# A two-layer transformer pair on one core: which operand stands still in the first two feed-forward products

## The chip, the cores and the metric

The kernel runs on one core of a Trainium2 chip. The metric is the device time of one execution in microseconds (us), taken as the median over several executions. Five engines work side by side and meet through semaphores: PE (TensorE, the matrix array; the profile lists its weight loads apart, as PEld), DVE (VectorE), ACT (ScalarE), POOL (GpSimd) and SP (SyncE), which here issues most of the transfers.

## What is computed

256 tokens of width 1024 pass through a first block (sparse attention, a short convolution and a mixture of experts) and then through a second block of two layers. All is float32. The change concerns the feed-forward that ends each of the two layers of the second block:

```python
def swiglu(h, w1, w3, w2):
    return (jax.nn.silu(h @ w1) * (h @ w3)) @ w2
...
    for layer in range(DEPTH_2):
...
        hn = modulate(rms_norm_2(h, norm_ffn_g[layer]), sh2, sc2)
        h = h + g2 * swiglu(hn, ffn_w1[layer], ffn_w3[layer], ffn_w2[layer])
    return rms_norm_2(h, final_g)
```

`w1` and `w3` are 1024 x 2816 and `w2` is 2816 x 1024 in each layer, so the feed-forward's weights are some 35 MB a layer.

## The kernel before

Up to about 1160 us the kernel works through the first block, most of it reading 190 pieces of 2 MB of expert weights. Then come the second block's attention layer, its feed-forward (layer 0, from about 1286 to 1471 us of the profiled execution), a short pooling mixer, the second feed-forward (layer 1, about 1495 to 1681 us) and the final norm.

**Number format.** A float32 value is split into a high part of type float32r and a low part, which is the rest, also float32r. A product of two such values is three matmuls: high x high, high x low, low x high. `high` (L877) and `low` (L880) are the helpers on DVE; `high_pieces` (L811) makes high parts of weights on ACT. The tokens lie turned, features on partitions: `hh` (tile mixT_parts) is the high part of the normed input and `hl` (tile hT_parts) its low part, each 8 blocks of 128 features x 256 tokens.

**Chunks.** The 2816 inner columns go by 11 chunks of 256 (`NF`, `FCH`), so there are 22 chunks in both layers. For one chunk PE's `ffn_step` (L2173 to 2213) does this:

- First two products, L2181, L2182 and L2186. For each half `f` of the 256 inner columns and for `j` = 0 (w1) and 1 (w3), 24 matmuls: 128 weight columns are stationary, the 256 tokens move. The result is turned as the tokens are: inner columns on partitions, tokens along the bank. A chunk has 96 such matmuls.
- Inner value. ACT takes silu of the w1 half (L830), DVE multiplies it by the w3 half (`hidden`, L1511), takes the high part (L878) and the low part (L881). That turned form is what the third product needs as its stationary operand.
- Third product, `down` (L2195 to 2197): 24 matmuls a chunk, 128 tokens of the inner value stationary, 512 columns of w2 moving. It adds up in four PSUM banks over all 11 chunks.

The first products of a chunk use two of four PSUM banks, alternating by chunk, so that chunk g+1's products need not wait for the readers of chunk g.

**What DVE and ACT do beside it.** While PE works on chunk g, ACT makes the high parts of chunk g+1's weights (L816: four pieces of 128 x 1024 for w1 and w3, two for w2), and DVE makes the low parts (`low13`, four pieces, and `low2`, one piece of 128 x 2048). In layer 0, DVE also works off the modulation weights of the next layer: `ada_blocks` (L1485, four blocks of 128 x 1024 a chunk, two from each of two transfers). Each engine runs its instructions in the order written; `ffn_step` on each engine sets that order. Loops (`Fori`) take two chunks a turn.

**Transfers.** SP loads w1 and w3 of chunk g (2 MB) when chunk g-2's first products are done (`f_h`), and w2 (1 MB) when its third product is done (`f_out`). Between them stand the loads of the modulation weights (L463), 1 MB each, which wait until DVE has used the half that they overwrite (`ad_used`).

**End of a layer.** `residual_ffn` (L1354) reads the four banks as they are finished (`f_out`, `y_first`): a piece of 128 x 1024 for the first 128 tokens, then two of 128 x 512. In layer 0's last chunk DVE does this after `low2` of layer 1's first chunk.

Of the kernel before, what the change touches and what calls it, by code (L numbers as in the profile page):

```python
# [8 lines left out]
F32R = mybir.dt.float32r  # L9
# [5 lines left out]
P = 128  # L15
# [95 lines left out]
def build(nc, A, out):  # L111
    with ExitStack() as ctx:
# [176 lines left out]
        def CB(n):  # L289
# [14 lines left out]
        cv_sq, cv_sum, cv_sd, cv_y, cv_mix = map(sem, ["cv_sq", "cv_sum", "cv_sd", "cv_y", "cv_mix"])  # L304
        blk_ready, hid_act, hidT_tr, hidT_ev, kc_mm, kc_n, kc_tr, kc_ready = map(
            sem, ["blk_ready", "hid_act", "hidT_tr", "hidT_ev", "kc_mm", "kc_n", "kc_tr",
                  "kc_ready"])
# [8 lines left out]
        lg_mm, lg_gx, lg_ex, lg_mask, lg_rank, xT_tr, xT_ev, ov_ready = map(  # L316
            sem, ["lg_mm", "lg_gx", "lg_ex", "lg_mask", "lg_rank", "xT_tr", "xT_ev", "ov_ready"])
# [9 lines left out]
        f_h, f_s, f_g, f_out, h_split, w_low, w13_split, w2_split = map(  # L327
            sem, ["f_h", "f_s", "f_g", "f_out", "h_split", "w_low", "w13_split", "w2_split"])
# [182 lines left out]
        def _(act):  # L511
# [44 lines left out]
            for h in range(NH):  # L556
# [21 lines left out]
                                 ACT.Silu).then_inc(hidT_ev, 1)  # L578
# [5 lines left out]
            nc.scalar.activation(sq.rearrange("p (f t) -> p f t", f=4), cT, ACT.Square).then_inc(cv_sq, 1)  # L584
            done(act, RW[2])
            for t in range(NT):
# [4 lines left out]
                                 bias=epsc).then_inc(cv_sd, 1)  # L591
# [14 lines left out]
            last.then_inc(cv_sd, 1)  # L606
# [211 lines left out]
            def ffn_step(l, c, i=None, more=True):  # L818
# [48 lines left out]
        def _(dve):  # L867
# [100 lines left out]
            def head_squares(n, kk):  # L968
# [20 lines left out]
            dve.wait_ge(kc_mm, 1)  # L989
# [11 lines left out]
               sd24[0:NC, 2:4].unsqueeze(2).to_broadcast([NC, 2, HD]), ALU.mult).then_inc(kc_n, 1)  # L1001
            split_w(RW[2], 280)
            kn = V("kn")
            dve.wait_ge(kc_tr, 1)
            ts(kcT[:, 0:NC], ps[:, 7, 256:256 + NC], kn[:, 0:1], None, ALU.mult).then_inc(kc_ready, 1)
# [509 lines left out]
            def ffn_step(l, c, i=None, more=True):  # L1515
# [9 lines left out]
                if more:  # L1525
                    low13(g + 1, i, (0, 1))
# [855 lines left out]
```

## Time and profile before

| what | value |
|---|---|
| executions, median | 1687.99 us (1687.84, 1687.99, 1694.84) |
| the profiled execution: span from first to last instruction | 1689.8 us |
| mean granted clock of TensorE over the span | 0.90 of full speed |
| PE busy | 1351.4 us (80%) |
| PE weight loads busy | 829.4 us (49%) |
| DVE busy | 625.3 us (37%) |
| ACT busy | 295.3 us (17%) |
| HBM traffic | 349 GB/s over the span |

The span is what the device measures of that one execution; its time is not given in another way, and it is 1.8 us above the median. An engine's busy time is a share over stages with different limits, so it says little by itself. A matmul's row gives its start and a modelled end; since matmuls overlap, the pace of a run of matmuls is read from start to start, not from their durations.

### The profile page before, as it was taken

To read this page: it belongs to the slowest core of one execution; us is meant where nothing else is said; L and a number is where in the kernel's file an instruction comes from. 1 tells how busy PE (TensorE), PEld (TensorE's weight loads), DVE (VectorE), ACT (ScalarE), POOL (GpSimd) and SP (SyncE) were. 2 spreads that over 40 slices of the span, in tenths; PEclk is the share of its full clock that TensorE was granted. 3 is DMA by queue.
4 is the path that set the end of the run, shared out by engine and by line. 5 is a ranking of instruction groups with operands and counts; after the bars stand their busy time and mean duration, and the time that the engine had idled before them with its cause. 6 is when DMAs were issued, how large, how long until landed. Compare 5 with 4: busy or idle time off the path is not lost.

```text
span 1689.8 us, 23534 instructions
## 1 busy us (share of the span) xinstructions
PE 1351.4 (80%) x9998; PEld 829.4 (49%) x9999; DVE 625.3 (37%) x1116; ACT 295.3 (17%) x565; POOL 5.0 (0%) x10
## 2 busy tenths in 40 slices
PE   6899997776667667766665677567999999999997
PEld 4797763322112212221221222123768999989997
DVE  2666453401110100110010101004668878775555
ACT  2015421000000000000000000001344343443433
POOL 1000000000000000000000000000000000000000
PEclk8999999988788878787887887888999999999999
DMA  9989979899999999999999999998306887635451
GB/s 402 361 335 420 428 297 403 372 432 431 432 431 432 431 432 431 432 431 432 431 432 431 432 431 432 431 431 366 150 1 241 338 335 293 271 138 193 180 198 51
DMA packets 48563, 590.08 MB, mean 349 GB/s; under 512 B 5580, under 2 KB 8044, under 8 KB 9848
## 3 DMA queue, kind: packets, MB, share of 16 engines
q1 hardware_dynamic: 44912, 583.91, 82.6%
q10 hardware_dynamic: 3592, 5.31, 1.0%
q8 instruction: 45, 0.74, 0.2%
q14 instruction: 14, 0.11, 0.0%
HBM read 586.58 MB, written 2.62 MB: 349 GB/s over the span
## 4 chain that ended last, share of the span: by engine, by line
DMA 50%; PE 41%; DVE 5%; ACT 2%; issue 1%; SPq 0%; DVEq 0%; ACTq 0%
DMA ring<-in_w 46%; PE ps L2186 5%; PE ps L2181 5%; PE ps L2182 5%; PE ps L1673 3%; PE ps L1983 3%; PE ps L2004 3%; PE ps L1864 2%; PE ps L2195 2%; PE ps L2197 2%; PE ps L2196 2%; DMA ring<-in_w_in 2%; DMA ring<-in_w_ada 2%; PE ps L1603 1%; PE ps L2135 1%
## 5 line engine op out<-in xcount | busy, mean ns | idle before, releaser
L1983 PE MATMUL ps<-ring,mixT 128*32 128x512 f32 x2016 | 296.6, 724 | 160.0 <-DMA ring<-in_w 158.5
L2004 PE MATMUL ps<-ring,arena 128*32 128x512 f32 x1024 | 176.3, 824 | 112.1 <-DMA ring<-in_w 103.2
L1983 PEld LDWEIGHTS ps<-ring,mixT 128*32 128x32 f32 x2016 | 61.4, 120 | 370.5 <-issue 192.1
L881 DVE TENSOR_TENSOR ring_parts<-ring,ring_parts 128x1024 fp32r<-128x1024 f32 (+3 forms) x119 | 189.6, 1625 | 71.8 <-ACT ring_parts L816 71.4
L1269 DVE TENSOR_TENSOR arena<-arena,ps 128x512 f32<-128x512 f32 x16 | 11.0, 687 | 486.0 <-PE ps L1983 486.0
L2181 PE MATMUL ps<-mixT_parts,ring_parts 128*128 128x256 f32 x704 | 169.6, 281 | 0.6 <-issue 0.3
L2182 PE MATMUL ps<-mixT_parts,ring_parts 128*128 128x256 f32 x704 | 169.4, 281 | 0.0
L704 ACT ACTIVATE arena<-ps 128x512 f32<-128x512 f32 x16 | 9.6, 597 | 819.3 <-PE ps L1983 819.3
L816 ACT ACTIVATE ring_parts<-ring 128x1024 fp32r<-128x1024 f32 x126 | 124.1, 1050 | 152.1 <-DMA ring<-in_f 151.9
L2004 PEld LDWEIGHTS ps<-ring,arena 128*32 128x32 f32 x1024 | 33.5, 131 | 235.7 <-DMA ring<-in_w 151.7
L2181 PEld LDWEIGHTS ps<-mixT_parts,ring_parts 128*128 128x128 f32 x704 | 133.2, 189 | 2.1 <-issue 0.7
L2182 PEld LDWEIGHTS ps<-mixT_parts,ring_parts 128*128 128x128 f32 x704 | 132.9, 189 | 0.7
L1276 DVE TENSOR_TENSOR arena<-ps,gB 128x1024 f32<-128x1024 f32 x16 | 19.6, 1224 | 256.2 <-PE ps L2004 256.2
L2186 PE MATMUL ps<-hT_parts,ring_parts 128*128 128x256 f32 x704 | 97.2, 281 | 0.3 <-DVE hT_parts L881 0.3
L2186 PEld LDWEIGHTS ps<-hT_parts,ring_parts 128*128 128x128 f32 x704 | 89.1, 189 | 0.7 <-DVE hT_parts L881 0.7
L1942 PEld LDWEIGHTS ps<-arena,xn 128*128 128x128 f32 x512 | 61.2, 199 | 21.0 <-issue 21.0
L2195 PE MATMUL ps<-ring_parts,arena_parts 128*128 128x512 f32 x176 | 68.6, 390 | 0.1
L2197 PE MATMUL ps<-ring_parts,arena_parts 128*128 128x512 f32 x176 | 68.5, 389 | 0.0
L2196 PE MATMUL ps<-ring_parts,arena_parts 128*128 128x512 f32 x176 | 68.5, 389 | 0.0
L1942 PE MATMUL ps<-arena,xn 128*128 128x128 f32 x512 | 64.2, 286 | 0.1
L2012 PE MATMUL ps<-arena 128*128 128x512 f32 x128 | 59.8, 611 | 1.3 <-DVE arena L1276 1.3
L1603 PE MATMUL ps<-ring,cond 128*32 128x128 f32 x1536 | 50.0, 292 | 7.0 <-DMA ring<-in_w_ada 6.9
(414 smaller groups left out, 1439.2 us busy)
## 6 DMA issues: line engine op xcount, KB each, us to landing
ring<-in_w SPq DMA_DIRECT2D x190, 2048.0 KB, 25.8
ring<-in_f SPq DMA_DIRECT2D x22, 2048.0 KB, 7.6
ring<-in_w_ada SPq DMA_DIRECT2D x12, 2048.0 KB, 14.9
ring<-in_ada_w SPq DMA_DIRECT2D x12, 2048.0 KB, 15.7
ring<-in_f SPq DMA_DIRECT2D x22, 1024.0 KB, 6.9
modrow<-in_adaT SPq DMA_DIRECT2D x12, 1024.0 KB, 8.9
arena<-in_adaT SPq DMA_DIRECT2D x12, 1024.0 KB, 9.5
ring<-in_w_in SPq DMA_DIRECT2D x5, 2048.0 KB, 18.0
```

The costliest lines, as they stand in the source:

```text
L816: nc.scalar.activation(out[:, cols].bitcast(F32R), v[:, cols], ACT.Copy).then_inc(signal, 1)
L881: return tt(out.bitcast(F32R), v, hi, ALU.subtract)
L1603: last = mm(ps[32 * j:32 * j + 32, bank + s // 4, (s % 4) * P:(s % 4 + 1) * P], cond[:, cset, k, :], w[:, k, j * P:(j + 1) * P], start=(k ...
L1942: last = mm(ps[:, 2 + k // 4, (k % 4) * P:(k % 4 + 1) * P], xn[:, t, k * P:(k + 1) * P], Ssel[:, t, :], start=(t == 0), stop=(t == NT - 1))
L1983: last = mm(ps[rows[u], j, :], XeT[:, 2 * m + k, rows[u]], w[:, u, k * FE:(k + 1) * FE], start=(m == 0 and k == 0), stop=(m == 3 and k == 1))
L2004: last = mm(ps[rows[u], m, :], heT[:, k, rows[u]], w[:, u, m * 512:(m + 1) * 512], start=(k == 0), stop=(k == FE // P - 1))
L2181: mm(o, wH[:, k, col], hh[:, k, :], start=(k == 0), stop=False)
L2182: mm(o, wL[:, k, col], hh[:, k, :], start=False, stop=False)
L2186: last = mm(o, wH[:, k, col], hl[:, k, :], start=False, stop=(k == KD - 1))
L2195: mm(o, r(gH[:, b, tk]), vH[:, f, col], start=(c == 0 and f == 0), stop=False, skip_group_check=True)
L2196: mm(o, r(gH[:, b, tk]), vL[:, f, col], start=False, stop=False, skip_group_check=True)
L2197: return mm(o, r(gL[:, b, tk]), vH[:, f, col], start=False, stop=(c == NF - 1), skip_group_check=True)
```

## The change

In the first two products the operands swap places. For each half `t` of the tokens, 128 tokens of `hh` or `hl` are stationary and a whole row block of 512 weight columns (256 of w1, then 256 of w3) moves: 24 matmuls of 128 x 512 for each half, 48 a chunk. The result now has tokens on partitions, the w1 columns in the left half of one bank and the w3 columns in the right half. ACT takes silu of the left half, DVE multiplies by the right half. The product is float32 and lies the wrong way for the third product, so PE turns it: `turned(t)` transposes two blocks of 128 x 128 into the left half of the same bank. ACT copies that to the high part (float32r), DVE subtracts to get the low part, now reading PSUM. The third product then takes its stationary operand by token half `t` and column half `f`, and runs all of `t` = 0 before `t` = 1.

With it come new semaphores (`f_m`: DVE's product is there, `f_t`: PE has turned it, `f_high`: ACT has made the high part), another order of the pieces on DVE and ACT, and, elsewhere in the program, several semaphores of the first block merged into one with higher counts (`cv_act`, `kc_pe`, `kc_dve`, `lg_mm`), at the same places and for the same events. DVE's own chain of waits (`link`) loses the two that stood between the multiply and the two parts.

```diff
-                for f in range(2):
-                    if more and f == 0:
-                        high_pieces(w13H[s], w13[s], 4, (w13_in[s], at), w_high)
-                    elif more:
-                        high_pieces(w2H[s], w2[s], 2, (w2_in[s], at), w_high)
-                    n = 2 * g + f + 1
+                if more:
+                    high_pieces(w13H[s], w13[s], 4, (w13_in[s], at), w_high)
+                for t in range(NT):
+                    n = 2 * g + t + 1
                     b = (n - 1) % 4
                     act.wait_ge(f_h, n if i is None else i * 4 + n)
                     nc.scalar.activation(gs[:, b, :], ps[:, b, 0:256], ACT.Silu).then_inc(f_s, 1)
+                    act.wait_ge(f_t, n if i is None else i * 4 + n)
+                    nc.scalar.activation(gH[:, b, :].bitcast(F32R), ps[:, b, 0:256], ACT.Copy).then_inc(f_high, 1)
+                if more:
+                    high_pieces(w2H[s], w2[s], 2, (w2_in[s], at), w_high)
...
-            def hidden(g, f, i):
-                n = 2 * g + f + 1
+            def hidden(g, t, i):
+                n = 2 * g + t + 1
                 b = (n - 1) % 4
                 dve.wait_ge(f_s, n if i is None else i * 4 + n)
-                link(tt(hid[:, b, :], gs[:, b, :], ps[:, b, 256:512], ALU.mult))
-                link(high(gH[:, b, :], hid[:, b, :]))
-                low(gL[:, b, :], hid[:, b, :], gH[:, b, :]).then_inc(f_g, 1)
+                tt(hid[:, b, :], gs[:, b, :], ps[:, b, 256:512], ALU.mult).then_inc(f_m, 1)
+            def low_hidden(g, t, i):
+                n = 2 * g + t + 1
+                b = (n - 1) % 4
+                dve.wait_ge(f_high, n if i is None else i * 4 + n)
+                low(gL[:, b, :], ps[:, b, 0:256], gH[:, b, :]).then_inc(f_g, 1)
...
                 if more:
                     low13(g + 1, i, (0, 1))
+                hidden(g, 0, i)
                 if ada:
                     ada_blocks(d, i, (2,), into)
-                hidden(g, 0, i)
+                low_hidden(g, 0, i)
                 if more:
-                    low13(g + 1, i, (2, 3))
+                    low13(g + 1, i, (2,))
+                hidden(g, 1, i)
+                low_hidden(g, 1, i)
+                if more:
+                    low13(g + 1, i, (3,))
                 if ada:
                     ada_blocks(d, i, (3,), into)
-                hidden(g, 1, i)
                 if more:
                     low2(g + 1, i)
...
-                    link.enter(i, 9 - l)
+                    link.enter(i, 1 - l)
...
-                for f in range(2):
-                    b = 2 * s + f
-                    for j in range(2):
-                        col = slice(j * FCH + f * P, j * FCH + (f + 1) * P)
-                        o = ps[:, b, j * T:(j + 1) * T]
-                        for k in range(KD):
-                            mm(o, wH[:, k, col], hh[:, k, :], start=(k == 0), stop=False)
-                            mm(o, wL[:, k, col], hh[:, k, :], start=False, stop=False)
-                        if i is None and c == 0 and f == 0 and j == 0:
-                            pe.wait_ge(h_split, 2 * l + 6)
-                        for k in range(KD):
-                            last = mm(o, wH[:, k, col], hl[:, k, :], start=False, stop=(k == KD - 1))
+                def turned(t):
+                    b = 2 * s + t
+                    pe.wait_ge(f_m, at(4, 2 * g + t + 1))
+                    for f in range(2):
+                        last = tr(ps[:, b, f * P:(f + 1) * P], hid[:, b, f * P:(f + 1) * P], ident)
+                    last.then_inc(f_t, 1)
+                for t in range(NT):
+                    o, tk = ps[:, 2 * s + t, :], slice(t * P, (t + 1) * P)
+                    for k in range(KD):
+                        mm(o, hh[:, k, tk], wH[:, k, :], start=(k == 0), stop=False)
+                        mm(o, hh[:, k, tk], wL[:, k, :], start=False, stop=False)
+                    if t:
+                        turned(0)
+                    elif i is None and c == 0:
+                        pe.wait_ge(h_split, 2 * l + 6)
+                    for k in range(KD):
+                        last = mm(o, hl[:, k, tk], wH[:, k, :], start=False, stop=(k == KD - 1))
                     last.then_inc(f_h, 1)
                 vH, vL = (r(v[s]).rearrange("p (k n) -> p k n", k=2) for v in (w2H, w2L))
                 pe.wait_ge(w2_split, at(2, g + 1))
                 def down(f, t, m):
-                    b = 2 * s + f
+                    b = 2 * s + t
                     o = ps[:, 4 + 2 * t + m, :]
-                    tk, col = slice(t * P, (t + 1) * P), slice(m * 512, (m + 1) * 512)
-                    mm(o, r(gH[:, b, tk]), vH[:, f, col], start=(c == 0 and f == 0), stop=False, skip_group_check=True)
-                    mm(o, r(gH[:, b, tk]), vL[:, f, col], start=False, stop=False, skip_group_check=True)
-                    return mm(o, r(gL[:, b, tk]), vH[:, f, col], start=False, stop=(c == NF - 1), skip_group_check=True)
+                    fk, col = slice(f * P, (f + 1) * P), slice(m * 512, (m + 1) * 512)
+                    mm(o, r(gH[:, b, fk]), vH[:, f, col], start=(c == 0 and f == 0), stop=False, skip_group_check=True)
+                    mm(o, r(gH[:, b, fk]), vL[:, f, col], start=False, stop=False, skip_group_check=True)
+                    return mm(o, r(gL[:, b, fk]), vH[:, f, col], start=False, stop=(c == NF - 1), skip_group_check=True)
                 pe.wait_ge(f_g, at(4, 2 * g + 1))
                 down(0, 0, 0)
+                down(1, 0, 0)
+                turned(1)
                 down(0, 0, 1)
+                down(1, 0, 1).then_inc(f_out, 1)
+                pe.wait_ge(f_g, at(4, 2 * g + 2))
                 down(0, 1, 0)
-                if c < NF - 1:
-                    down(0, 1, 1)
-                pe.wait_ge(f_g, at(4, 2 * g + 2))
-                down(1, 0, 0)
-                down(1, 0, 1).then_inc(f_out, 1)
-                if c < NF - 1:
-                    down(1, 1, 0)
-                else:
-                    down(1, 1, 0).then_inc(y_first, 1)
-                    down(0, 1, 1)
+                last = down(1, 1, 0)
+                if c == NF - 1:
+                    last.then_inc(y_first, 1)
+                down(0, 1, 1)
                 down(1, 1, 1).then_inc(f_out, 1)
```

How the instructions stand on the engines, of the kernel before and of the change apart. First PE, around the end of chunk 0's first products in layer 0 (arena holds `hid`, arena_parts its two parts; con holds the identity); before:

```order
L2182 MATMUL ps<-mixT_parts,ring_parts 128x256
L2186 MATMUL ps<-hT_parts,ring_parts 128x256 x8
L2195 MATMUL ps<-ring_parts,arena_parts 128x512 [waits f_g,w2_split]
L2196 MATMUL ps<-ring_parts,arena_parts 128x512
L2197 MATMUL ps<-ring_parts,arena_parts 128x512
```

and with the change:

```order
L2197 MATMUL ps<-ring_parts,mixT_parts 128x512
L2190 MATMUL ps<-con,arena 128x128 [waits f_m]
L2190 MATMUL ps<-con,arena 128x128
L2203 MATMUL ps<-ring_parts,hT_parts 128x512 x8
L2212 MATMUL ps<-ring_parts,arena_parts 128x512 [waits f_g,w2_split]
L2213 MATMUL ps<-ring_parts,arena_parts 128x512
L2214 MATMUL ps<-ring_parts,arena_parts 128x512
L2212 MATMUL ps<-ring_parts,arena_parts 128x512
L2213 MATMUL ps<-ring_parts,arena_parts 128x512
L2214 MATMUL ps<-ring_parts,arena_parts 128x512
L2190 MATMUL ps<-con,arena 128x128 [waits f_m]
L2190 MATMUL ps<-con,arena 128x128
```

Four transposes a chunk have come into PE's row, each pair behind a wait for DVE; the pair for the second half of the tokens stands six matmuls after the end of the first products, and the wait for its parts six matmuls behind it.

DVE in the same chunk, from the modulation blocks to `low2`; before:

```order
L1485 SCALAR_TENSOR_TENSOR modrow,modcol<-modrow 128x1024
L881 TENSOR_TENSOR ring_parts<-ring,ring_parts 128x1024 [waits w_high] x2
L1485 SCALAR_TENSOR_TENSOR arena,modcol<-arena,modrow 128x1024 [waits ad_in1]
L1511 TENSOR_TENSOR arena<-arena,ps 128x256 [waits f_s]
L878 CAST arena_parts<-arena 128x256 [waits chain_dve2]
L881 TENSOR_TENSOR arena_parts<-arena,arena_parts 128x256 [waits chain_dve2]
L881 TENSOR_TENSOR ring_parts<-ring,ring_parts 128x1024 [waits w_high] x2
L1485 SCALAR_TENSOR_TENSOR arena,modcol<-arena,modrow 128x1024
L1511 TENSOR_TENSOR arena<-arena,ps 128x256 [waits f_s]
L878 CAST arena_parts<-arena 128x256 [waits chain_dve2]
L881 TENSOR_TENSOR arena_parts<-arena,arena_parts 128x256 [waits chain_dve2]
L881 TENSOR_TENSOR ring_parts<-ring,ring_parts 128x2048 [waits w_high]
```

and with the change:

```order
L1486 SCALAR_TENSOR_TENSOR modrow,modcol<-modrow 128x1024
L882 TENSOR_TENSOR ring_parts<-ring,ring_parts 128x1024 [waits w_high] x2
L1512 TENSOR_TENSOR arena<-arena,ps 128x256 [waits f_s]
L1486 SCALAR_TENSOR_TENSOR arena,modcol<-arena,modrow 128x1024 [waits ad_in1]
L882 TENSOR_TENSOR arena_parts<-ps,arena_parts 128x256 [waits f_high]
L882 TENSOR_TENSOR ring_parts<-ring,ring_parts 128x1024 [waits w_high]
L1512 TENSOR_TENSOR arena<-arena,ps 128x256 [waits f_s]
L882 TENSOR_TENSOR arena_parts<-ps,arena_parts 128x256 [waits f_high]
L882 TENSOR_TENSOR ring_parts<-ring,ring_parts 128x1024 [waits w_high]
L1486 SCALAR_TENSOR_TENSOR arena,modcol<-arena,modrow 128x1024
L882 TENSOR_TENSOR ring_parts<-ring,ring_parts 128x2048 [waits w_high]
```

The third and fourth pieces of `low13` are taken apart, one before and one behind the second half's inner value; the fourth modulation block and `low2` now stand behind both. The casts (L878) are gone from DVE.

ACT in the same chunk, from the last pieces of the next chunk's w1 and w3; before:

```order
L816 ACTIVATE ring_parts<-ring 128x1024 x3
L830 ACT_TABLE_LOAD
L830 ACTIVATE arena<-ps 128x256 [waits f_h]
L816 ACTIVATE ring_parts<-ring 128x1024 [waits w2_in1]
L816 ACTIVATE ring_parts<-ring 128x1024
L830 ACTIVATE arena<-ps 128x256 [waits f_h]
```

and with the change:

```order
L815 ACTIVATE ring_parts<-ring 128x1024 x3
L827 ACT_TABLE_LOAD
L827 ACTIVATE arena<-ps 128x256 [waits f_h]
L829 ACTIVATE arena_parts<-ps 128x256 [waits f_t]
L827 ACTIVATE arena<-ps 128x256 [waits f_h]
L829 ACTIVATE arena_parts<-ps 128x256 [waits f_t]
L815 ACTIVATE ring_parts<-ring 128x1024 [waits w2_in1]
L815 ACTIVATE ring_parts<-ring 128x1024
```

Two copies of a turned block have come in, and the high parts of w2 have moved behind both silus.

## Rows read from the trace of the kernel before

**Rows 1.** Sums of a layer 0 stretch: length; PE, PEld, DVE, ACT, POOL; clock, DMA.

```profile
1394.00:1422.00 28.00, 28.00 (x196) 26.13 (x195) 24.01 (x37) 8.95 (x11) 0.00 (x0) 1.00 0.74 291
```

**Rows 2.** PE's timeline, one chunk of layer 0: start, duration, line, tiles, shape, count.

```profile
1386.80 0.28 PE L2181 MATMUL ps<-mixT_parts,ring_parts 128*128 128x256 f32 x1
...
1394.34 1.10 PE L2186 MATMUL ps<-hT_parts,ring_parts 128*128 128x256 f32 x8
1395.28 0.28 PE L2181 MATMUL ps<-mixT_parts,ring_parts 128*128 128x256 f32 x1
...
1397.17 1.11 PE L2186 MATMUL ps<-hT_parts,ring_parts 128*128 128x256 f32 x8
1398.11 0.39 PE L2195 MATMUL ps<-ring_parts,arena_parts 128*128 128x512 f32 x1
...
1403.55 0.28 PE L2181 MATMUL ps<-mixT_parts,ring_parts 128*128 128x256 f32 x1
```

**Rows 3.** PE's timeline in the attention layer before: tokens stationary, 512 weight columns moving.

```profile
1188.11 3.82 PE L1673 MATMUL ps<-ring_parts,mixT_parts 128*128 128x512 f32 x16
1191.77 2.00 PE L1673 MATMUL ps<-ring_parts,hT_parts 128*128 128x512 f32 x8
...
1195.44 0.38 PE L2063 MATMUL ps<-con,arena 128*128 128x128 f32 x2
1195.65 0.38 PE L2063 MATMUL ps<-con,wr 128*128 128x128 f32 x2
1195.79 2.09 PE L1673 MATMUL ps<-ring_parts,mixT_parts 128*128 128x512 f32 x8
1197.72 2.00 PE L1673 MATMUL ps<-ring_parts,hT_parts 128*128 128x512 f32 x8
```

**Rows 4.** Groups of instructions, 1270 us on: count, busy us, mean ns, idle before.

```profile
L1640 PE MATMUL ps<-con,xn 128*128 128x128 f32 x32 | 4.3, 277 | 0.8 <-DVE xn L912 0.8
```

**Rows 5.** ACT's and DVE's timelines in the chunk of rows 2.

```profile
1393.36 0.36 ACT L830 ACTIVATE arena<-ps 128x256 f32<-128x256 f32 x1
1394.41 2.01 ACT L816 ACTIVATE ring_parts<-ring 128x1024 fp32r<-128x1024 f32 x2 [0.69 <-DMA ring<-in_f]
1398.31 0.38 ACT L830 ACTIVATE arena<-ps 128x256 f32<-128x256 f32 x1 [1.89 <-PE ps L2186]
...
1398.72 0.42 DVE L1511 TENSOR_TENSOR arena<-arena,ps 128x256 f32<-128x256 f32 x1
```

**Rows 6.** DVE's and PE's timelines in chunk 2 of layer 0.

```profile
1333.23 0.42 DVE L881 TENSOR_TENSOR arena_parts<-arena,arena_parts 128x256 fp32r<-128x256 f32 x1
...
1333.22 0.39 PE L2197 MATMUL ps<-ring_parts,arena_parts 128*128 128x512 f32 x1
1333.71 0.50 PE L2195 MATMUL ps<-ring_parts,arena_parts 128*128 128x512 f32 x1
```

**Rows 7.** Timelines at the end of layer 0: DVE, then PE.

```profile
1466.84 2.28 DVE L881 TENSOR_TENSOR ring_parts<-ring,ring_parts 128x2048 fp32r<-128x2048 f32 x1
...
1469.19 1.22 DVE L1362 TENSOR_TENSOR xn<-ps,gB 128x1024 f32<-128x1024 f32 x1
...
1475.33 3.94 PE L2241 MATMUL ps<-arena,xn 128*128 128x136 f32 x32 [0.23 <-DVE xn L912]
```

**Rows 8.** PE's timeline, first chunk of layer 0; then the same place in layer 1.

```profile
1287.59 0.28 PE L2182 MATMUL ps<-mixT_parts,ring_parts 128*128 128x256 f32 x1
1288.02 1.20 PE L2186 MATMUL ps<-hT_parts,ring_parts 128*128 128x256 f32 x8 [0.16 <-DVE hT_parts L881]
1289.06 0.28 PE L2181 MATMUL ps<-mixT_parts,ring_parts 128*128 128x256 f32 x1
...
1289.97 0.28 PE L2181 MATMUL ps<-mixT_parts,ring_parts 128*128 128x256 f32 x1
...
1496.88 1.22 PE L2186 MATMUL ps<-hT_parts,ring_parts 128*128 128x256 f32 x8 [0.17 <-DVE hT_parts L881]
```

**Rows 9.** DVE's timeline at the end of layer 1.

```profile
1679.02 1.22 DVE L1362 TENSOR_TENSOR xn<-ps,gB 128x1024 f32<-128x1024 f32 x1 [1.90 <-PE ps L2197]
```

More of the change, by code:

```diff
@@ L303, in build @@
         win_act, win_dve, q_first = map(sem, ["win_act", "win_dve", "q_first"])
[L304 to L307, printed above, removed]
+        cv_act, cv_sum, cv_y, cv_mix = map(sem, ["cv_act", "cv_sum", "cv_y", "cv_mix"])
+        blk_ready, hid_act, hidT_tr, kc_pe, kc_dve = map(
+            sem, ["blk_ready", "hid_act", "hidT_tr", "kc_pe", "kc_dve"])
         tabr_mm, tabr_ev = sem("tabr_mm"), sem("tabr_ev")
@@ L577, in _ @@
             nc.scalar.activation(hidT[:, :, 0:30], ps[:, 7, 384:512].rearrange("p (v n) -> p v n", v=4)[:, :, 0:30],
-                                 ACT.Silu).then_inc(hidT_ev, 1)
+                                 ACT.Silu).then_inc(hid_act, 1)
             act.wait_ge(head_ss, 1)
@@ L583, in _ @@
             act.wait_ge(cv_y, 1)
-            nc.scalar.activation(sq.rearrange("p (f t) -> p f t", f=4), cT, ACT.Square).then_inc(cv_sq, 1)
+            nc.scalar.activation(sq.rearrange("p (f t) -> p f t", f=4), cT, ACT.Square).then_inc(cv_act, 1)
             done(act, RW[2])
@@ L605, in _ @@
                 last = nc.scalar.activation(mixT[:, 4 + f, :], cT[:, f, :], ACT.Copy, scale=V("outn")[:, 4 + f:5 + f])
-            last.then_inc(cv_sd, 1)
+            last.then_inc(cv_act, 1)
             q5 = q.rearrange("p t (h i d) -> p t h i d", h=2, d=HD)
@@ L987, in _ @@
             ada_round(1, 6)
-            dve.wait_ge(kc_mm, 1)
+            dve.wait_ge(kc_pe, 1)
             kc = ps[0:NC, 7, 0:128]
@@ L1046, in _ @@
             ts(kTw, ps[:, 2, 256:512], kn[:, 2:3], None, ALU.mult).then_inc(k_ready, 1)
-            dve.wait_ge(cv_sd, 2)
+            dve.wait_ge(cv_act, 3)
             for L in Ls:
@@ L1731, in _ @@
             ada_chunk(RA[7], 6, 3, 0)
-            pe.wait_ge(hidT_ev, 1)
+            pe.wait_ge(hid_act, 2)
             pe.wait_ge(misc_in, 64)
@@ L1740, in _ @@
                                       stop=(j == 1))
-            last.then_inc(kc_mm, 1)
+            last.then_inc(kc_pe, 1)
             pe.wait_ge(win_act, 2)
             features(RW[5], 512, 4, 0, low_parts(1, 4)).then_inc(ring_used, 2)
-            pe.wait_ge(kc_n, 1)
-            tr(ps[:, 7, 256:256 + NC], kcn[0:NC, :], ident[0:NC, 0:NC]).then_inc(kc_tr, 1)
+            pe.wait_ge(kc_dve, 1)
+            tr(ps[:, 7, 256:256 + NC], kcn[0:NC, :], ident[0:NC, 0:NC]).then_inc(kc_pe, 1)
             pe.wait_ge(ada_ev, 2)
@@ L1762, in _ @@
             last.then_inc(k_tr, 1)
-            pe.wait_ge(cv_sd, 1)
-            pe.wait_ge(kc_ready, 1)
+            pe.wait_ge(cv_act, 2)
+            pe.wait_ge(kc_dve, 2)
             def queries(u):
@@ L1932, in _ @@
             mm(ps[:, 1, 2 * E:3 * E], ones, msk[:, 0, :], start=True, stop=False)
-            mm(ps[:, 1, 2 * E:3 * E], ones, msk[:, 1, :], start=False, stop=True).then_inc(lg_rank, 1)
+            mm(ps[:, 1, 2 * E:3 * E], ones, msk[:, 1, :], start=False, stop=True).then_inc(lg_mm, 1)
             busy(0, 2)
```

20 lines of the change are left out of this document (10 added, 10 removed).

## The prediction

> **What bounds the kernel now.** I read the sums of a stretch inside the feed-forward first. PE is busy for all of its 28.00 us, at granted clock 1.00, the level of 2.4 GHz; DVE stands at 24.01, ACT at 8.95, the DMA share at 0.74 [rows 1]. So PE sets the pace there, and DVE has some 15% to spare in layer 0.
>
> Next, PE's timeline of one chunk. It starts at 1386.80, the third product at 1398.11, the next chunk at 1403.55 [rows 2]. The first products take 11.31 us for 96 matmuls, 0.1178 each; eight of them from 1394.34 to 1395.28 give 0.1175. The third product takes 5.44 us for 24 of 512 columns, 0.2267 each. A chunk lasts 16.75 us with no gap, so what the change adds to PE's row lengthens the chunk, and what it takes away shortens it, as long as no wait ends last.
>
> **The change on PE.** 96 matmuls of 256 columns become 48 of 512: the same columns, half the fixed cost. The trace holds the new form, with the same tiles as operands, in the attention layer: 16 starts from 1188.11 to 1191.77, 0.2288 each [rows 3]. The nearest other price is the third product's 0.2267. I take 0.2288, since the stationary operand is the same tile, and keep 0.2267 as the lower end. 48 x 0.2288 = 10.98 us, 0.33 less than 11.31.
>
> By a rule of the Trainium skill (page "TensorE: Matmul & The Clock Gate", section "Back-to-back issue gap") a warm matmul of N columns costs N/2.4 + 2.5 ns, some 109 ns at 256 and 216 at 512. That would be a saving of only 0.12 a chunk, 4.6 us worse over 22 chunks than mine. The rows are slower than the rule at both widths, and by more at 256; they decide.
>
> Added are four transposes a chunk, float32, 128 x 128. The trace has four amid such 512-column products: from 1195.44 to 1197.72 there are 4 transposes and 8 products [rows 3]; 2.28 - 8 x 0.2288 = 0.45 us, 0.11 each. So 0.45 goes on what 0.33 saved: **+0.12 a chunk, +2.7 us over 22**. At 0.2267 it would be +0.02 a chunk, +0.5 in all. The other end: if each transpose had to end before the next instruction starts, its mean duration of 277 ns counts [rows 4], and a chunk grows by 0.78.
>
> **The new waits.** Times from here are from the chunk's start. Links from rows: a 512-column matmul ends 0.39 after its start; PE's last matmul of a chunk ends at 1397.17 + 1.11 = 1398.28 [rows 2] and silu starts at 1398.31, takes 0.38, and the multiply starts at 1398.72 and takes 0.42 [rows 5]. From DVE to PE: the low part ends at 1333.65, PE starts at 1333.71 and that matmul lasts 0.11 longer than its like, 0.17 together [rows 6]. For ACT's copy from PSUM the trace has no lone row of this size in the feed-forward; I take silu's 0.38.
>
> - *First turn.* PE reaches it at 40 x 0.2288 = 9.15. Silu of the first half started at 1393.36, that is 6.56 after the chunk's start, behind ACT's pieces; from silu's start to the multiply's end it takes 0.83 [rows 5], so to 7.4. Over a microsecond to spare. What was moved off this path (the third modulation block) only helps.
> - *First parts.* The transposes end at 9.54; copy to 9.95, low part (0.42, as the multiply) to 10.42, PE needs it at 9.38 + 8 x 0.2288 = 11.21. Covered by 0.6.
> - *Second turn.* The first products' last matmul starts at 10.98 and ends at 11.37; silu 11.41 to 11.79, multiply 11.83 to 12.25, PE could turn at 12.42. It arrives after six matmuls at 11.21 + 1.36 = 12.57. **Covered by 0.15.** DVE has one piece of `low13` in between, 10.42 to 11.6 (half of `low2`'s 2.28 [rows 7]), free 0.2 in time.
> - *Second parts.* Transposes end at 12.95; copy to 13.37, low part to 13.84, PE could go on at 14.01 and arrives at 12.57 + 0.22 + 1.36 = 14.15. **Covered by 0.14.**
> - *Next chunk.* The fourth `low13` piece ends at 15.0, the next chunk starts at 16.87. ACT's two w2 pieces take 2.01 [rows 5], 13.4 to 15.4; with the fourth modulation block before it `low2` runs some 16.2 to 18.5, and is needed 11 us into the next chunk. I cost all of that at nothing; its cover is PE's stream. If the second parts came late, `low13`'s last piece would be late next, with 1.9 us to spare.
> - *Queues.* SP's loads of w1 and w3 wait for the same products as before. The load of the second modulation half waits for the fourth block, which moves back about 4 us; behind it on SP stands the w2 load, which waits for the chunk's end anyway. POOL has no part.
>
> **Once in the program.** (a) In both layers PE waits in chunk 0 for the low part of the input: 1287.59 to 1289.06 is 1.47 for nine starts that take 1.06; layer 1 shows the same row [rows 8]. The 16 products ahead of that wait now take 3.7 us instead of 1.9, so it goes: -0.8. (b) After that wait chunk 0 ran at 0.114 (1289.06 to 1289.97, eight starts [rows 8]), so 80 matmuls there save 0.3 less: +0.3. (c) Chunk 2 stood 0.37 for a low part that was queued behind two `low13` pieces [rows 6]: start to start 0.49 and 0.11 more in the duration, against 0.23. The new order puts one piece there: -0.4. (d) End of layer 0: `low2` ran from 1466.84, 13.05 into chunk 10, and the residual followed it at 1469.19, ahead of a chain with PE's next work at its end (L2241, waiting for DVE) [rows 7]. Now `low2` waits for ACT's pieces until 15.4: **+2.4**. (e) End of layer 1: the residual starts when the first tokens' banks are done [rows 9], then DVE runs on. These are now done 12 matmuls before the end instead of 9: -0.7.
>
> **Sum.** 2.7 - 0.8 + 0.3 - 0.4 + 2.4 - 0.7 = +3.5 us on the profiled span of 1689.8. That span is 1.8 above the median of the runs; I put the difference on the median, 1687.99: **1691.5 us**. About 0.5%, 8.4 us, is what can be told from no change.
>
> **Rivals.**
>
> 1. *The second half's round trips are not covered* (slower). PE, ACT, DVE and PE again must each answer within six matmuls, twice a chunk. It decides from 0.15 us on that a link is longer than I read it; 0.4 late on both costs (0.25 + 0.26) x 22 = 11.2, so 1702.7. For it: two thin covers in a row, on engines that also carry 24 of 28 us of other work [rows 1], and a copy whose price I borrowed. Against it: ACT has nothing else then, and DVE one piece that ends in time. 9%.
> 2. *Transposes do not overlap* (slower): 88 x (0.277 - 0.1125) = +14.5, 1706.0. The four in the attention layer speak against it [rows 3]; those had no wait ahead. 3%. The Trainium skill has some 275 ns for one in a kernel's context (the same page, section "Part 4: PE-mode transpose"); that agrees with the duration of one [rows 4], not with the spacing of four [rows 3].
> 3. *The 512-column products run at the bare clock* (faster): halving the weight loads frees the stream, and 512 columns at 2.4 GHz take 0.2133: 1056 x (0.2288 - 0.2133) = 16.4 less, 1675.1. PEld is busy 26.13 of 28 [rows 1], which speaks for loads that press; two places where 512 columns already move at 0.2267 and 0.2288 speak against it. 3%.
> 4. *PE idles longer at the end of layer 0* and the clock falls to its lower level for the pooling products: at most L2241's 3.94 us again [rows 7]. Inside my own range.
>
> **How the numbers follow.** The forecast has 83%, the three rivals 15%, and 2% are left for what I do not see, shared by both sides. The range: down to 1687, with 0.2267 for the products (-2.2) and no delay at the end of layer 0 (-2.4); up to 1699, with both round trips 0.3 late ((0.15 + 0.16) x 22 = 6.8) or the clock's fall and one late trip. Faster by over 0.5% only by rival 3 and a rest: 4%. Slower by rivals 1 and 2 and a rest: 13%. Within 0.5%: 83%.
>
> **What would show it.** A chunk of 16.8 to 16.9 us from start to start; products at 0.227 to 0.229 and a pair of transposes adding 0.22; no idle time before the transposes or the third product; DVE's residual at the end of layer 0 over 2 us later in its chunk. I am wrong on PE if products come nearer to 0.213 or transposes cost more than 0.15, and on the waits if PE's rows show idle time after DVE in every chunk.

## The result and the profile after

The changed kernel takes 1698.5 us (median of 7 executions, 1694.89 to 1702.95), the kernel before 1687.99 (7 executions, 1687.07 to 1694.84). The ratio is 1.0048, 95% interval 1.0034 to 1.0062: 8.1 us slower, between 5.7 and 10.5; the two medians by themselves are 10.5 us apart (1.0062). I forecast 1691.5 and "within 0.5%"; the time lies in the range, near its upper end, and the ratio just inside the bound. That it came out inside owes something to luck: the part of the loss that belongs to the change is nearly twice my sum, as the table below shows.

The profiled execution of the changed kernel took 1694.89 us, the fastest of the seven; its span is 1693.1. So the two spans, 1689.8 and 1693.1, are 3.3 apart, less than the ratio says. What differs between the programs lies in the feed-forward, and there each chunk's start can be read from PE's timeline: the first row of the feed-forward, then chunks 10, 11, 20 and 21, of the kernel after:

```profile
1282.48 0.47 PE L2196 MATMUL ps<-ring_parts,mixT_parts 128*128 128x512 f32 x1 [0.31 <-issue]
...
1451.86 0.39 PE L2196 MATMUL ps<-ring_parts,mixT_parts 128*128 128x512 f32 x1
...
1494.95 0.50 PE L2196 MATMUL ps<-ring_parts,mixT_parts 128*128 128x512 f32 x1 [0.27 <-DVE mixT_parts L879]
...
1647.44 0.39 PE L2196 MATMUL ps<-ring_parts,mixT_parts 128*128 128x512 f32 x1
...
1667.73 0.48 PE L2196 MATMUL ps<-ring_parts,mixT_parts 128*128 128x512 f32 x1
```

The same five places in the kernel before (PE's timeline), and the start of chunk 21's third product:

```profile
1285.75 0.36 PE L2181 MATMUL ps<-mixT_parts,ring_parts 128*128 128x256 f32 x1 [0.30 <-issue]
...
1453.79 0.28 PE L2181 MATMUL ps<-mixT_parts,ring_parts 128*128 128x256 f32 x1
...
1494.56 0.39 PE L2181 MATMUL ps<-mixT_parts,ring_parts 128*128 128x256 f32 x1 [0.26 <-DVE mixT_parts L878]
...
1645.86 0.28 PE L2181 MATMUL ps<-mixT_parts,ring_parts 128*128 128x256 f32 x1
...
1664.31 0.36 PE L2181 MATMUL ps<-mixT_parts,ring_parts 128*128 128x256 f32 x1
...
1675.30 0.39 PE L2195 MATMUL ps<-ring_parts,arena_parts 128*128 128x512 f32 x1
```

From start to start, and to the end of the span, this gives (us; the last column is my forecast's share of each stretch):

| stretch | before | after | difference | forecast |
|---|---|---|---|---|
| chunks 0 to 9 | 168.04 | 169.38 | +1.34 | +0.7 |
| chunk 10 and the end of layer 0 | 40.77 | 43.09 | +2.32 | +2.5 |
| chunks 11 to 19 | 151.30 | 152.49 | +1.19 | +0.7 |
| chunk 20 and what follows it | 18.45 | 20.29 | +1.84 | +0.1 |
| chunk 21 to the end | 25.49 | 25.37 | -0.12 | -0.6 |
| feed-forward stretch | 404.05 | 410.62 | **+6.57** | +3.4 |

The table has the stretch as the unit of this study. The time ahead of it does not belong to the change: in the eight profiles of this study whose programs run the same work ahead of it, at the same places in memory, the feed-forward began anywhere from 1280.89 to 1285.75. In the pair above the changed kernel happened to begin 3.3 us early, which is why its span hides half of the loss. (Stretches that end with the span are good to some 0.05 us, as a span is given to a tenth.)

**Inside a chunk** nearly all went as worked out. First the sums of the stretch that [rows 1] show (length; PE, PEld, DVE, ACT, POOL; clock, DMA share, GB/s), then PE's timeline of one chunk, the answer to [rows 2], then the transposes' group (lines view, 1380 to 1450: count, busy, mean ns, idle before):

```profile
1394.00:1422.00 28.00, 28.00 (x127) 22.95 (x126) 22.59 (x31) 11.31 (x17) 0.00 (x0) 1.00 0.81 293
```

```profile
1401.10 0.39 PE L2196 MATMUL ps<-ring_parts,mixT_parts 128*128 128x512 f32 x1
...
1410.03 0.39 PE L2197 MATMUL ps<-ring_parts,mixT_parts 128*128 128x512 f32 x1
1410.26 0.38 PE L2190 MATMUL ps<-con,arena 128*128 128x128 f32 x2
1410.40 2.08 PE L2203 MATMUL ps<-ring_parts,hT_parts 128*128 128x512 f32 x8
1412.31 0.39 PE L2212 MATMUL ps<-ring_parts,arena_parts 128*128 128x512 f32 x1
...
1413.67 0.38 PE L2190 MATMUL ps<-con,arena 128*128 128x128 f32 x2
1413.81 0.48 PE L2212 MATMUL ps<-ring_parts,arena_parts 128*128 128x512 f32 x1
1414.12 0.39 PE L2213 MATMUL ps<-ring_parts,arena_parts 128*128 128x512 f32 x1
...
1418.00 0.39 PE L2196 MATMUL ps<-ring_parts,mixT_parts 128*128 128x512 f32 x1
```

```profile
L2190 PE MATMUL ps<-con,arena 128*128 128x128 f32 x18 | 3.4, 270 | 0.0
```

PE is still busy throughout at clock 1.00, PEld down from 26.13 to 22.95. From 1401.10 to 1410.03 there are 39 steps of 0.2290: the price of [rows 3]. The chunk lasts 16.90, the next 16.96, in turn, 16.93 on average: +0.18 on 16.75. No idle time stands before a transpose. What each answers to, in ACT's and then DVE's timeline of this chunk:

```profile
1407.50 0.36 ACT L827 ACTIVATE arena<-ps 128x256 f32<-128x256 f32 x1
1410.68 0.39 ACT L829 ACTIVATE arena_parts<-ps 128x256 fp32r<-128x256 f32 x1 [2.82 <-PE ps L2190]
1412.51 0.38 ACT L827 ACTIVATE arena<-ps 128x256 f32<-128x256 f32 x1 [1.45 <-PE ps L2203]
1414.09 0.38 ACT L829 ACTIVATE arena_parts<-ps 128x256 fp32r<-128x256 f32 x1 [1.20 <-PE ps L2190]
```

```profile
1411.09 0.42 DVE L882 TENSOR_TENSOR arena_parts<-ps,arena_parts 128x256 fp32r<-128x256 f32 x1 [1.64 <-ACT arena_parts L829]
1411.44 1.22 DVE L882 TENSOR_TENSOR ring_parts<-ring,ring_parts 128x1024 fp32r<-128x1024 f32 x1
1412.92 0.42 DVE L1512 TENSOR_TENSOR arena<-arena,ps 128x256 f32<-128x256 f32 x1 [0.27 <-ACT arena L827]
1414.51 0.43 DVE L882 TENSOR_TENSOR arena_parts<-ps,arena_parts 128x256 fp32r<-128x256 f32 x1 [1.16 <-ACT arena_parts L829]
```

Less 1401.10, the copy of the first half starts at 9.58 (forecast 9.54), its low part ends at 10.41 (10.42), the second multiply ends at 12.24 (12.25), the second turn is at 12.57 (12.57), the second low part ends at 13.84 (13.84).

**At the end of layer 0** (DVE, then PE; the answer to [rows 7]) the residual L1363 waits behind the low part of w2, and PE idles 2.35 us before the pooling products, where it idled 0.23:

```profile
1467.21 2.29 DVE L882 TENSOR_TENSOR ring_parts<-ring,ring_parts 128x2048 fp32r<-128x2048 f32 x1 [0.34 <-ACT ring_parts L815]
...
1469.57 1.22 DVE L1363 TENSOR_TENSOR xn<-ps,gB 128x1024 f32<-128x1024 f32 x1
...
1475.71 3.94 PE L2256 MATMUL ps<-arena,xn 128*128 128x136 f32 x32 [2.35 <-DVE xn L913]
```

**Between chunks 20 and 21** stands the wait I did not see. PE makes the gate of layer 1 there (16 matmuls, `gate_columns`), for which DVE must have added the biases of the last modulation blocks (`ada_biases`). DVE, then PE, after:

```profile
1663.51 2.29 DVE L882 TENSOR_TENSOR ring_parts<-ring,ring_parts 128x2048 fp32r<-128x2048 f32 x1
1665.71 0.16 DVE L1493 TENSOR_TENSOR modcol<-modcol,arena 128x8 f32<-128x8 f32 x1
...
1664.17 0.39 PE L2214 MATMUL ps<-ring_parts,arena_parts 128*128 128x512 f32 x1
1665.93 2.05 PE L1637 MATMUL ps<-con,modcol 128*128 128x128 f32 x16 [1.37 <-DVE modcol L1493]
```

And before, DVE, then PE:

```profile
1661.11 0.16 DVE L1492 TENSOR_TENSOR modcol<-modcol,arena 128x8 f32<-128x8 f32 x1
...
1662.38 0.39 PE L2197 MATMUL ps<-ring_parts,arena_parts 128*128 128x512 f32 x1
1662.60 1.95 PE L1627 MATMUL ps<-con,modcol 128*128 128x128 f32 x16
```

Before, the biases were done 1.33 us ahead of PE; after, they come behind PE's last matmul, since the fourth modulation block and the low part of w2 have moved to the chunk's end.

### The profile page after: what moved, and what is told of

Same layout as the page of the kernel before. It is cut to its first block, busy times and chain, and to the rows that moved or that the text cites. A ratio compares the mean times of both kernels' runs of the same rounds, so it can differ in the third digit from the quotient of the medians.

```text
span 1693.1 us, 21551 instructions
## 1 busy us (share of the span) xinstructions
PE 1351.6 (80%) x9031; PEld 785.8 (46%) x9031; DVE 613.7 (36%) x1072; ACT 310.9 (18%) x609; POOL 5.0 (0%) x10
## 4 chain that ended last, share of the span: by engine, by line
DMA 50%; PE 42%; DVE 5%; ACT 2%; issue 1%; SPq 0%; DVEq 0%; ACTq 0%
DMA ring<-in_w 46%; PE ps L2196 5%; PE ps L2203 5%; PE ps L2197 5%; PE ps L1683 3%; PE ps L1993 3%; PE ps L2014 3%; PE ps L1874 2%; PE ps L2214 2%; PE ps L2212 2%; PE ps L2213 2%; DMA ring<-in_w_in 2%; DMA ring<-in_w_ada 2%; PE ps L1613 1%; PE ps L2145 1%
## 5 line engine op out<-in xcount | busy, mean ns | idle before, releaser
L2014 PE MATMUL ps<-ring,arena 128*32 128x512 f32 x1024 | 172.7, 809 | 113.0 <-DMA ring<-in_w 104.0
L2196 PE MATMUL ps<-ring_parts,mixT_parts 128*128 128x512 f32 x352 | 137.9, 392 | 0.6 <-issue 0.3
L2197 PE MATMUL ps<-ring_parts,mixT_parts 128*128 128x512 f32 x352 | 137.9, 392 | 0.0
L2203 PE MATMUL ps<-ring_parts,hT_parts 128*128 128x512 f32 x352 | 89.8, 397 | 0.0
L2196 PEld LDWEIGHTS ps<-ring_parts,mixT_parts 128*128 128x128 f32 x352 | 66.1, 188 | 15.8 <-issue 0.7
L2197 PEld LDWEIGHTS ps<-ring_parts,mixT_parts 128*128 128x128 f32 x352 | 66.1, 188 | 14.3
L2203 PEld LDWEIGHTS ps<-ring_parts,hT_parts 128*128 128x128 f32 x352 | 64.5, 188 | 12.8
## 6 DMA issues: line engine op xcount, KB each, us to landing
ring<-in_w_in SPq DMA_DIRECT2D x5, 2048.0 KB, 18.5
```

The source lines that it names most:

```text
L2014: last = mm(ps[rows[u], m, :], heT[:, k, rows[u]], w[:, u, m * 512:(m + 1) * 512], start=(k == 0), stop=(k == FE // P - 1))
L2196: mm(o, hh[:, k, tk], wH[:, k, :], start=(k == 0), stop=False)
L2197: mm(o, hh[:, k, tk], wL[:, k, :], start=False, stop=False)
L2203: last = mm(o, hl[:, k, tk], wH[:, k, :], start=False, stop=(k == KD - 1))
```

## The experiments

For each, the stretch runs from the feed-forward's first product to the end of the span, as in the table.

**The turns left out** (the change's other half alone):

```diff
-                    if t:
-                        turned(0)
-                    elif i is None and c == 0:
+                    if not t and i is None and c == 0:
...
-                turned(1)
...
-                    act.wait_ge(f_t, n if i is None else i * 4 + n)
-                    nc.scalar.activation(gH[:, b, :].bitcast(F32R), ps[:, b, 0:256], ACT.Copy).then_inc(f_high, 1)
+                    act.wait_ge(f_m, n if i is None else i * 4 + n)
+                    nc.scalar.activation(gH[:, b, :].bitcast(F32R), hid[:, b, :], ACT.Copy).then_inc(f_high, 1)
...
-                low(gL[:, b, :], ps[:, b, 0:256], gH[:, b, :]).then_inc(f_g, 1)
+                low(gL[:, b, :], hid[:, b, :], gH[:, b, :]).then_inc(f_g, 1)
```

> The changed kernel without its four transposes a chunk: ScalarE's copy and VectorE's low part read the unturned inner value in SBUF, so the third product contracts the wrong axis; the rest is kept. It is the one half of the change (tokens stationary, 512 columns moving) alone. My forecast priced a transpose at 0.1125 us: then a chunk in the loop goes from 16.93 to 16.48, 0.27 less than the 16.75 of the kernel before. Second theory: the turns also slow the products behind them (the rows after a turn show 229 to 236 ns instead of 226.7), so their whole price is 16.93 - (48 x 0.2289 + 24 x 0.2267) = 0.50: chunk 16.43, and the stretch from the first product of the feed-forward to the end of the span falls from 410.62 to 399.6. Rival (each transpose stops PE for its 277 ns): chunk 15.8.

Measured: chunk 16.43, stretch 398.7. PE's timeline, a chunk's start, its third product, and the next chunk's start:

```profile
1396.29 0.39 PE L2189 MATMUL ps<-ring_parts,mixT_parts 128*128 128x512 f32 x1
...
1407.28 0.39 PE L2203 MATMUL ps<-ring_parts,arena_parts 128*128 128x512 f32 x1
...
1412.71 0.39 PE L2189 MATMUL ps<-ring_parts,mixT_parts 128*128 128x512 f32 x1
```

The products take 10.99 (forecast 10.98) and the third 5.43. So the wide products save 0.32 a chunk, as the rows said, and not 0.12. By the Trainium skill (page "TensorE: Matmul & The Clock Gate", section "Back-to-back issue gap") the rule that gave the 0.12 is that of a single matmul by itself; in this stream both widths are slower than it, 0.1178 at 256 columns and 0.2290 at 512. The four turns cost 16.93 - 16.43 = 0.50, not 0.45. The rest shows in the rows above: the first product behind a turn holds the next one for 0.31 us (1413.81 to 1414.12) where 0.227 is the pace, and the pace settles only over the next matmuls. A turn's price is 0.125 with what it does to its followers, far from its duration of 0.27.

**The residual first**:

```diff
-                if more:
+                if more and not (l == 0 and c == NF - 1):
                     low2(g + 1, i)
...
                 low_h(3 + l)
+                if l:
+                    low2(NF, None)
                 ffn_step(l, 0)
...
+                late = l and c == 0
-                if ada:
+                if ada and not late:
                     ada_blocks(d, i, (0, 1), into)
```

The blocks (0, 1) of that one chunk (chunk 11) then stand behind its first multiply, block 2 ahead of block 3.

> The changed kernel with VectorE's low part of w2 for chunk 11 taken out of the end of layer 0 and put behind the low part of the input at the start of layer 1 (the first two modulation blocks of chunk 11 go behind its first multiply to make room). My theory, step (d): the residual of layer 0 starts 2.7 us earlier in its chunk, and PE's idle of 2.35 us ahead of the pooling products goes: from the start of chunk 10 to the first product of layer 1 43.09 falls to 40.4 to 40.8. Rival: the residual's start is not what the pooling waits for (ScalarE's squares, or PE's own filler matmuls): 43.09 stays within 0.3. Chunk 11 stays at 17.05 if its new place is covered; if not, it grows by up to 2.3.

Measured: 40.44 for chunk 10 and the end of layer 0, chunk 11 at 17.02, stretch 408.3. DVE's residual and PE's pooling products, which start the moment PE's filler ends, with no idle time:

```profile
1465.66 1.22 DVE L1363 TENSOR_TENSOR xn<-ps,gB 128x1024 f32<-128x1024 f32 x1
...
1471.90 3.87 PE L2259 MATMUL ps<-arena,xn 128*128 128x136 f32 x32
```

Step (d) of my sum is right in place and size, and the move gives back 2.65, a little more than the change had cost there.

**The gate inside chunk 21**:

```diff
                     last.then_inc(f_h, 1)
+                    if l and c == NF - 1 and t == 0:
+                        gate_columns(2, 40, 0)
...
                 ffn_step(l, NF - 2)
-                if l:
-                    gate_columns(2, 40, 0)
                 ffn_step(l, NF - 1)
```

> The changed kernel with PE's 16 gate matmuls of layer 1 moved from between chunks 20 and 21 to behind the first 24 products of chunk 21. My theory: PE waits there for VectorE, which the new order has at the modulation sums only after the fourth block and the low part of w2; the wait of 1.37 us goes, and the 16 matmuls (1.80 us) cost the same where they now stand. Chunk 20's start to chunk 21's start: 20.29 falls to 16.93; chunk 21's start to the end of the span: 25.37 grows to 27.2; together 1.4 to 1.7 less. Rival: the wait only moves (to ScalarE's copy of the gate, 1.06 us, ahead of the first silu of chunk 21): together within 0.4 of 45.66.

Measured: 16.96 for chunk 20 and 27.08 from chunk 21 on, together 44.04: 1.6 less than the 45.66 of the table. The wait is gone and nothing took its place. But the stretch is 411.0, not 409.0, for this run met something else at the end of layer 0, which this edit doesn't touch. PE's pooling products, then the sums of their stretch (columns as above), and under them those of the same products in the changed kernel:

```profile
1479.13 5.61 PE L2256 MATMUL ps<-arena,xn 128*128 128x136 f32 x32 [2.36 <-DVE xn L913]
```

```profile
1479.10:1484.70 5.60, 5.57 (x33) 5.60 (x34) 2.17 (x5) 2.20 (x6) 0.00 (x0) 0.70 0.02 4
```

```profile
1475.70:1479.60 3.90, 3.89 (x33) 3.90 (x34) 2.16 (x5) 2.17 (x6) 0.00 (x0) 1.00 0.01 4
```

The idle time is that of the changed kernel (2.35), but here the granted clock fell: 0.70 over the products, part of them at 1.2 GHz (0.50 from 1481 to 1483 us), and they took 5.61 instead of 3.94. That is my fourth rival, at 1.67 us of the 3.94 that I had as its most; in the profile of the changed kernel the clock stayed at 1.00 through the same gap. Three more profiles have such an idle time there (1.94 with the turns left out, 2.37 with the pieces together, 2.36 with the tiles at 0, the last two further down), and their products took 3.94 or 3.95. So the fall came in one execution of five, and in none of the eight without the long idle time; that the idle time brought it is likely and not shown, and how often it comes these few profiles cannot say.

**The pieces together again**:

```diff
                 if more:
-                    low13(g + 1, i, (2,))
+                    low13(g + 1, i, (2, 3))
                 hidden(g, 1, i)
                 low_hidden(g, 1, i)
-                if more:
-                    low13(g + 1, i, (3,))
```

> The changed kernel with one edit of its order undone: VectorE makes the third and fourth low pieces of w1 and w3 together ahead of the second multiply, as the kernel before does. My theory (the second half's cover is thin, 0.15 us by my forecast): the second multiply ends 0.9 to 1.0 us later, PE stands 0.7 to 0.85 before the second turn in every chunk that splits pieces; chunk 17.6 to 17.8 instead of 16.93, the stretch of the feed-forward 425 to 429 instead of 410.62. Rival: the second half has more slack than I worked out and PE shows no idle time there; 16.93 stays.

Measured: chunk 17.44 to 17.49, stretch 421.1. DVE's second multiply, then PE's second turn in the chunk that starts at 1390.26:

```profile
1402.86 0.41 DVE L1512 TENSOR_TENSOR arena<-arena,ps 128x256 f32<-128x256 f32 x1
...
1403.33 0.44 PE L2188 MATMUL ps<-con,arena 128*128 128x128 f32 x2 [0.32 <-DVE arena L1512]
```

The mechanism is the forecast one, the wait smaller: +0.53 a chunk, not 0.7 to 0.85. (The 0.32 in the row counts from the modelled end of the matmul ahead; from start to start this step grew by 0.49.) The turn follows the multiply's end (1403.27) by 0.06, where I charged 0.17 for that link. So the second turn's cover in the changed kernel, whose multiply ends at 12.24 and whose turn starts at 12.57, is some 0.27, not 0.15. The new order of the pieces is worth some 10 us to the changed kernel.

**The semaphores alone**: the kernel before with `cv_sq` and `cv_sd` made one, likewise `kc_*`, `lg_rank`, `hidT_ev`, for example

```diff
-            pe.wait_ge(hidT_ev, 1)
+            pe.wait_ge(hid_act, 2)
```

> The kernel before with the part of the change that lies outside the feed-forward alone: the merged semaphores (no instruction moves). My theory: they cost nothing, and what the medians show beyond the 6.6 us of the feed-forward's stretch (10.5 in all) is scatter of the stage ahead of it; ratio to the kernel before 0.9985 to 1.0015, feed-forward stretch 404.0 (up to 404.5). Rival: the merged semaphores bring a wait in the first layers, worth 2 to 4 us; ratio 1.0012 to 1.0024.

Measured: ratio 0.9991 (0.9978 to 1.0004), stretch 404.4. They cost nothing that can be measured.

**Both moves together**: the two edits above in one kernel.

> The changed kernel with both moves, the low part of w2 behind the residual of layer 0 and the gate matmuls of layer 1 inside chunk 21. My theory: the two add: 410.6 - 2.65 - 1.62 = 406.3 for the feed-forward's stretch, 2.3 over the kernel before (404.05), which is the 0.18 a chunk; ratio to the kernel before 1.000 to 1.0025. It also has no idle time left ahead of the pooling products, and so no fall of the clock there. Rival: the whole-time difference has another source than the feed-forward; the ratio stays at 1.0035 or above.

Measured: stretch 406.4, as the sum said, and ratio 1.0013 (0.9999 to 1.0028), 2.2 us of time for 2.35 of stretch, though the interval reaches down to no difference. With the two waits gone most of the loss is gone; what stays is the longer chunk, 22 x 0.18 = 4.0, less what the change saves at the starts of the layers, in chunk 2 and at the layers' ends.

**The place of the input's tiles** in the changed kernel and in the one before:

```diff
         ring = sb("ring", [P, NS, CHUNK])
+        hT = sb("hT", [P, KD, T])
+        mixT = sb("mixT", [P, KD, T])
...
-        hT = sb("hT", [P, KD, T])
-        mixT = sb("mixT", [P, KD, T])
```

The tiles between the old place and the new shift too, by 16 KB, which leaves their place within 512 bytes as it was.

> The changed kernel with the two tiles of the input's high and low part (hT, mixT) allocated right behind the weights' ring, at 0 of 512 bytes instead of 192; nothing else moves. Theory: the 228.9 ns of the first products against the 226.7 of the third, whose operands both lie at 0, comes from the stationary operand's place; then the products run at 226.7 and a chunk at 16.78 to 16.83. Rival: the place has no part in it, the pace depends on the order of the instructions; 228.9 and 16.93 stay.

Measured, changed kernel: chunk 16.83, stretch 408.9. PE's timeline from the chunk's start to the first turn:

```profile
1384.98 0.39 PE L2196 MATMUL ps<-ring_parts,mixT_parts 128*128 128x512 f32 x1
...
1394.05 0.38 PE L2190 MATMUL ps<-con,arena 128*128 128x128 f32 x2
```

40 products in 9.07, 0.2268 each: the third product's price, the lower end that I had kept.

> The kernel before with the same two tiles moved to 0 of 512 bytes; here they are the moving operand of the first products. Theory: the place of the operand makes the difference between 117.8 ns and the 113.3 that the same products show in chunks 0 and 21; then 113.3 in every chunk, 16.32 instead of 16.75, and the stretch 395 instead of 404. Rival: the pace is a state of the stream that a wait ahead of it sets, as chunks 0 and 21 suggest (both start behind one); 117.8 and 16.75 stay.

Measured, kernel before: the other way. Chunk 16.98, stretch 409.3; from its start to the third product:

```profile
1388.42 0.28 PE L2181 MATMUL ps<-mixT_parts,ring_parts 128*128 128x256 f32 x1
...
1399.93 0.40 PE L2195 MATMUL ps<-ring_parts,arena_parts 128*128 128x512 f32 x1
```

11.51 for 96, 0.1199 each, and chunk 21 has the slower pace too. Two more places were tried in the kernel before, by allocating `wr`, or `ctxcol` and `small`, ahead of the two tiles (which gives some of the tiles near them another place as well).

> The kernel before with the input's two tiles (moving operand of the first products there) at 256 of 512 bytes, by allocating another tile ahead of them. The products showed 119.9 ns at 0 and 117.8 at 192. Theory (a place sets the pace, and 192 is only one of the better ones): somewhere between 113.3 and 117.8, chunk 16.3 to 16.75, and the stretch 395 to 404. Rival (192 is the best for this role): 118 to 120, chunk 16.75 to 17.0.

Measured: chunk 16.98, stretch 409.3.

> The kernel before with the same two tiles at 128 of 512 bytes. Theory as for 256: between 113.3 and 117.8 ns for one of the first products, chunk 16.3 to 16.75. Rival: 118 to 120, chunk 16.75 to 17.0.

Measured: chunk 17.00, stretch 409.5. Both theories of a better place fall: of the four places tried 192 is the best for tiles that move, and costs 0.10 a chunk where they are stationary. The change took over a place that suited the old roles.

**All three together**: both moves and the tiles at 0.

> The changed kernel with both moves and with the input's two tiles at 0 of 512 bytes: the best form of it that the runs so far point to. My theory: 406.4 less what the place gave (16.93 to 16.83 a chunk, 20 times, some 2.0) makes 404.2 to 404.8 for the feed-forward's stretch, the 404.05 of the kernel before within 0.8; ratio to the kernel before 0.9985 to 1.0015. Rival: the gains do not add (the stall of chunk 2 or a new one); stretch 405.5 or more.

Measured: stretch 404.3, ratio 1.0003 (0.9991 to 1.0015). The best form of the change equals the kernel before; no run that still turns the blocks beats it.

## Why the prediction came out as it did

**Right.** PE is the bound inside a chunk, and the change trades a saving on the products for turns that eat it: products 0.2290 against 0.2288, third product 0.2267, the links from the first turn on within 0.04 us, no idle time before a turn. Rivals 1 to 3 fall with these rows, and the run with the pieces together shows what rival 1 would have looked like. Steps (a) and (e) came out in size: chunk 11 fell from 17.32 to 17.05 although its loop neighbours grew by 0.18, and the -0.12 at the end holds 0.18 of growth and the 0.32 named below. Step (d) measured +2.3 with its chunk's own growth in it, against 2.5.

**Mis-sized.**

- *The four turns*, "0.45, 0.11 each": they cost 0.50. I took the price from one group of four turns; here two pairs stand apart, and I counted the third product behind its pair at its settled pace. The chunk grows by 0.18 instead of 0.12: some 1.3 us over 22.
- *Step (b)* counted chunk 0's faster pace of 0.114 as lost, but chunk 21 before ran at it too: 96 products from 1664.31 took 10.99 where a chunk in the loop takes 11.31. Another 0.3, most of the gap at step (e) (-0.12 instead of -0.6). In chunk 0 that pace depends on the execution: with the semaphores alone, whose feed-forward is that of the kernel before, the products behind the wait went at 0.1178 and the chunk took 17.29 instead of 16.93.
- *Step (c)*, the stall of chunk 2: gone in the profile of the changed kernel (16.93), but chunk 2 took 17.15, 17.23 and 17.27 in three runs of kernels with its order of pieces. It was 16.92 with both moves. It depends on the execution, and -0.4 was not to be counted on.

**The step that failed** is the one on the next chunk's pieces, "with the fourth modulation block before it `low2` runs some 16.2 to 18.5", costed "at nothing; its cover is PE's stream". I asked who needs the low part of w2, and not who needs what stands on DVE behind the two. In most chunks nobody does; at the end of layer 0 it is the residual, which I saw; behind chunk 20 it is `ada_biases`, with PE's gate behind it, which I did not. It shows as 1.37 us of idle time, and the run with the gate inside chunk 21 gives 1.6 back: half of the 3.1 us by which the stretch missed my sum.

**The rest of the distance**, from 1691.5 to the median of 1698.5, is 7.0, of which the stretch explains 3.1. The run with the semaphores alone shows that nothing outside the feed-forward got slower. The ratio's interval, 5.7 to 10.5 us, holds the stretch's 6.57. The rest stays open in its parts. Some of it may lie in the base that I put the sum on: the kernel before had medians of 1691.15 (23 executions) and 1690.13 (17) beside the later runs, 2 to 3 us above the 1687.99 of its seven. Executions in which the clock falls add 1.67. And the start of the feed-forward wanders over 4.9 us from profile to profile, which moves a median of 7; how it lay in the executions without a profile is not known.

## What to carry to other kernels

When an instruction is moved back in an in-order queue, list everything that stands behind it at every place where the loop's pattern ends (first, last and next-to-last step, between layers): what the steady state hides can cost its full length there. Price a small instruction in a stream of large ones by leaving it out, since it also disturbs those behind it. When two operands change roles, try their places in memory again.

## What was not expected of the hardware

- The place of a tile changes PE's pace. At 0, 128, 192 and 256 of 512 bytes per partition the 256-column products with these tiles moving took 119.9, 119.9, 117.8 and 119.9 ns on average over a chunk of the loop; with them stationary, 512-column products took 228.9 at 192 and 226.7 at 0. Why is open.
- The same products at the same places ran at 113.3 ns in most of chunk 0 and in chunk 21 of the kernel before, and at 117.8 in all chunks between. In another execution of the same feed-forward (the semaphores alone) chunk 21 ran at 113.3 again, but chunk 0 at 113.3 ahead of its wait and 117.8 behind it. What sets the pace there was not found; it would be worth 0.4 us a chunk.
- Idle times of 2.35, 2.36 and 2.37 us ahead of the pooling products left the granted clock at 1.00 in three executions, and one of 2.36 was followed by a mean of 0.70 in another.
